# A recurrence's input products regrouped ahead of its chain, and attention weights turned by transposes

**Profile.** How to read it: one execution, slowest core, us unless ns; L and a number is a source line. 1 busy time by engine, 2 the same in 40 slices (tenths; PEclk the granted TensorE clock), 3 DMA queues, 4 the chain that set the end, 5 groups by cost and what they waited for, 6 DMA issues and landing times. The chain is left out here.

```text
span 4546.8 us, 52124 instructions
## 1 busy us (share of the span) xinstructions
PE 3627.6 (80%) x22076; PEld 2156.1 (47%) x22076; DVE 1219.0 (27%) x2348; ACT 656.5 (14%) x1258; POOL 308.9 (7%) x454
## 2 busy tenths in 40 slices
PE   7998688988978877599389998696777499757776
PEld 3767347546533444388333332455667436432222
DVE  2213221322322128663300000123443234220000
ACT  1113001101010102331100000112211112110000
POOL 0000000000000000000101111004542000000000
PEclk9997799989888988799599999796767699879999
DMA  3200132342452100000489997210100201169999
GB/s 120 73 20 1 37 107 65 132 155 77 142 192 92 32 33 20 28 1 33 162 327 395 397 393 287 97 33 15 20 14 13 77 21 63 62 257 404 402 404 360
DMA packets 263547, 632.29 MB, mean 139 GB/s; under 512 B 63748, under 2 KB 114644, under 8 KB 256278
## 3 DMA queue, kind: packets, MB, share of 16 engines
q1 hardware_dynamic: 253270, 605.89, 35.8%
q0 software_dynamic: 10048, 23.07, 2.2%
HBM read 591.03 MB, written 37.90 MB: 138 GB/s over the span
## 5 line engine op out<-in xcount | busy, mean ns | idle before, releaser
L379 PE MATMUL bank<-weights_l,hT_l 128*128 128x512 f32 (+2 forms) x1824 | 603.7, 492 | 26.3 <-DMA weights_l<-in_w_in 19.8
L379 PEld LDWEIGHTS bank<-weights_l,hT_l 128*128 128x128 f32 x1824 | 385.5, 215 | 239.8 <-issue 171.9
L375 PE MATMUL bank<-hT_l,weights_l 128*128 128x512 f32 (+1 forms) x928 | 328.5, 517 | 38.4 <-DMA weights_l<-in_w_in 23.9
L1731 PE MATMUL bank<-expert_weights_l,expert_tokensT_l 128*32 128x512 f32 x3072 | 337.9, 596 | 11.8 <-DMA expert_weights_l<-in_moe_w 10.1
L1931 PE MATMUL bank<-expert_weights_l,expert_tokensT_l 128*64 128x512 f32 x1024 | 238.8, 611 | 90.8 <-DMA expert_weights_l<-in_moe_w 89.7
L375 PEld LDWEIGHTS bank<-hT_l,weights_l 128*128 128x128 f32 x928 | 178.8, 193 | 186.9 <-issue 163.7
L1241 PE MATMUL bank<-hT_l,gate_weights_r 128*128 128x512 f32 x384 | 212.8, 706 | 23.0 <-DMA gate_weights_r<-in_w_in 23.0
L1731 PEld LDWEIGHTS bank<-expert_weights_l,expert_tokensT_l 128*32 128x32 f32 x3072 | 107.5, 110 | 228.1 <-issue 227.2
L1614 POOL DMA_INDIRECT expert_rows_l<-normed_rows,row_numbers_l x16 | 15.4, 960 | 2763.9 <-DVE row_numbers_l L1610 2759.6
L1931 PEld LDWEIGHTS bank<-expert_weights_l,expert_tokensT_l 128*64 128x64 f32 x1024 | 77.8, 139 | 241.5 <-issue 177.4
L1766 PE MATMUL bank<-expert_weights_l,rows 128*32 128x512 f32 x1536 | 167.9, 592 | 0.9 <-ACT rows L1806 0.9
(11 more groups left out here) (456 smaller groups left out, 4727.3 us busy)
## 6 DMA issues: line engine op xcount, KB each, us to landing
expert_weights_l<-in_moe_w SPq DMA_DIRECT2D x192, 2048.0 KB, 25.1
ada_weights_r<-in_ada_w SPq DMA_DIRECT2D x48, 1024.0 KB, 5.0
weights_l<-in_w_in SPq DMA_DIRECT2D x10, 2048.0 KB, 7.6
weights_l<-in_w_in SPq DMA_DIRECT2D x16, 1024.0 KB, 5.3
gate_weights_r<-in_w_in SPq DMA_DIRECT2D x12, 1024.0 KB, 6.4
weights_l<-in_od_w_in SPq DMA_DIRECT2D x7, 1024.0 KB, 5.2
gate<-gate_rows_r SPq DMA_DIRECT2D x24, 256.0 KB, 2.4
weights_l<-in_ev_w_in SPq DMA_DIRECT2D x3, 2048.0 KB, 10.2
```

What stands on the lines that cost most here:

```text
L375: ins = pe.matmul(bank[:n, :m], w_sb[:, k, s:s + n], xT[:, k, t:t + m], start=k == 0, stop=k == kt - 1)
L379: ins = pe.matmul(bank[:rows_of_tile(x), :n], x, w_sb[:, k, :n], start=k == 0, stop=k == kt - 1)
L1731: return pe.matmul(bank[q * STRIP:(q + 1) * STRIP, :], xs[:, k, e, g * STRIP:(g + 1) * STRIP], w[:, j, h * HALF:(h + 1) * HALF], start=k = ...
```

**Old kernel.**

- median of 3 executions: 4556.31 us (4549.44 to 4567.61)
- the profiled execution, its own time: 4548.57 us
- its span: 4546.8 us
- TensorE matmul busy: 3627.6 us, 80%
- TensorE weight load busy: 2156.1 us, 47%
- VectorE busy: 1219.0 us, 27%
- ScalarE busy: 656.5 us, 14%
- GpSimd busy: 308.9 us, 7%
- mean granted TensorE clock: 0.883

**Computes.**

```python
def dense_attention(q, k, v):
    scale = q.shape[-1] ** -0.5
    s = jnp.einsum('bqhd,bkhd->bhqk', q, k).astype(jnp.float32) * scale
    p = jax.nn.softmax(s, -1).astype(v.dtype)
    return jnp.einsum('bhqk,bkhd->bqhd', p, v)

def wkv7_step(S, inp):
    r, w, k, v, a, b = inp
    sa = jnp.einsum('bhvk,bhk->bhv', S, a)
    S = S * w[:, :, None, :] + sa[..., None] * b[:, :, None, :] + v[..., None] * k[:, :, None, :]
    return S, jnp.einsum('bhvk,bhk->bhv', S, r)

def rwkv_mixer(u, uc, ...):
    ...
    for d in range(2):
        S0 = jnp.zeros((B, RW_HEADS, RW_N, RW_N), jnp.float32)
        S_c, yc_d = direction(cx, d, S0)
        _, yl_d = direction(lat, d, S_c)
    ...

def neighbourhood_attention(q, k, v, k_ctx, v_ctx, rpb):
    ...
        p = jax.nn.softmax(s, -1).astype(v.dtype)
        o = jnp.einsum('bhcij,bicjhd->bchd', p[..., :n_loc].reshape(B, H, GRID_W, kh, kw), v_win)
        return o + jnp.einsum('bhcn,bnhd->bchd', p[..., n_loc:], v_ctx)
```

**Modification.** The turning of the attention weights is written as a transpose instruction in place of a matmul by the identity. In the recurrence the four chunks no longer have a bank in turn: chunks 0 and 1 share one PSUM bank, chunks 2 and 3 another, each in a half of its own. `added(j)` now makes the input products of chunks j and j + 2, in turn head by head, all of the first kind for a pair of heads before those of the second. `added(0)` is issued in a turn of its own, `added(1)` after it together with the first step, and the later steps no longer issue input products.

```diff
             for i, (a, b, _) in enumerate(units[n][1][c * 4:c * 4 + 4]):
-                ins = pe.matmul(t_bank[m % 2][:b - a, i * P:i * P + P], s[:, n % R, a:b], core.ident[:, :],
-                                start=True, stop=True)
+                ins = pe.transpose(t_bank[m % 2][:b - a, i * P:i * P + P], s[:, n % R, a:b], core.ident[:, :])
             ins.then_inc(t_filled.sem, t_filled.one())
...
+    def place(i, p):
+        return slice((i % 2 * RCT + p) * RN, (i % 2 * RCT + p + 1) * RN)
+
...
-    def added(i):
-
-        if i >= 2:
-            pe.wait_ge(emptied.sem, v0 + i - 1)
-        r, bank = rows(i), s_bank[i % 2]
-        for h, (e, m, p) in enumerate(at):
-            n, o = slice(h * RN, h * RN + RN), slice(p * RN, p * RN + RN)
-            pe.matmul(bank[e:e + RN, o], bn[r, n], B[r, m, RN:], start=h < 2, stop=False, skip_group_check=True)
-            pe.matmul(bank[e:e + RN, o], kn[r, n], vnat[r, tt, n], start=False, stop=False, skip_group_check=True)
+    def added(j):
+
+        for p in range(RCT):
+            for kind in range(2):
+                for e in range(2):
+                    h = 2 * p + e
+                    n = slice(h * RN, h * RN + RN)
+                    for i in (j, j + 2):
+                        r = rows(i)
+                        out = s_bank[i // 2][e * RN:e * RN + RN, place(i, p)]
+                        if kind == 0:
+                            pe.matmul(out, bn[r, n], B[r, place_of(h), RN:], start=j == 0 and p == 0, stop=False,
+                                      skip_group_check=True)
+                        else:
+                            ins = pe.matmul(out, kn[r, n], vnat[r, tt, n], start=False, stop=False, skip_group_check=True)
+        return ins
 
     def stepped(i):
 
         if i:
             pe.wait_ge(emptied.sem, v0 + i)
         for h, (e, m, p) in enumerate(at):
-            o = slice(p * RN, p * RN + RN)
-            ins = pe.matmul(s_bank[i % 2][e:e + RN, o], phi[e:e + RN, i, o], S[e:e + RN, i, p, :],
+            ins = pe.matmul(s_bank[i // 2][e:e + RN, place(i, p)], phi[e:e + RN, i, p * RN:p * RN + RN], S[e:e + RN, i, p, :],
                             start=False, stop=True, skip_group_check=True)
         ins.then_inc(filled.sem, filled.one())
-        dve.wait_ge(filled.sem, f0 + i + 1)
+        dve.wait_ge(filled.sem, f0 + i + 2)
         cc = i if d == 0 else NCH - 1 - i
-        dve.tensor_tensor(S[:, (i + 1) % NCH], s_bank[i % 2][:, 0:RCT * RN].rearrange("p (c n) -> p c n", n=RN),
+        half = s_bank[i // 2][:, i % 2 * RCT * RN:i % 2 * RCT * RN + RCT * RN]
+        dve.tensor_tensor(S[:, (i + 1) % NCH], half.rearrange("p (c n) -> p c n", n=RN),
                           bc(edge[:, cc], RN), ALU.mult).then_inc(emptied.sem, emptied.one())
...
-    added(0)
-    stepped(0)
+    added(0).then_inc(filled.sem, filled.one())
     if latent:
         within()
+    yield True
+    pe.wait_ge(filled.sem, f0 + 1)
     added(1)
+    stepped(0)
     yield True
     for i in range(1, NCH):
         if latent:
             carried(i - 1)
         stepped(i)
-        if i + 1 < NCH:
-            added(i + 1)
         yield True
...
-    core.emptied_by += [(emptied.sem, emptied.n), (emptied.sem, v0 + NCH - 1), (emptied.sem, v0 + NCH)]
+    core.emptied_by += [(emptied.sem, emptied.n), (emptied.sem, v0 + NCH // 2), (emptied.sem, v0 + NCH)]
```

**Estimate beforehand.** The prediction took TensorE to bound both attentions, and in the recurrence saw it busy 53.88 of 70 us with three lines of work taking turns. It summed 4556 - 50 (attentions) - 40 (recurrence) = 4466 us, range 4430 to 4507.

**After the run.** Change in run time: -1.8%.

The kernel after took 4474.5 us (median of 4, 4472.03 to 4476.85) against 4559.95 us before (median of 4, 4549.44 to 4567.61): a ratio of 0.9819 with a 95% interval of 0.9805 to 0.9833. By that ratio the gain is some 82 us; the two medians lie 85 us apart. The two profiled executions differ by 72 us, 4546.8 us of span before and 4475.0 after; the one before was the fastest of its kernel.

A forecast was written before the change was run, and what follows sets the result against it.

The forecast's parts named there:

- The price of the turning: Both attentions: 352 weight blocks as transposes at 0.12 us each cost 42 us instead of 101.6, 59 less.
- The discount for new waits: Both attentions: of the 59 us saved, 50 count on the path, the rest going to new waits.
- the term of the sum: Both attentions: turning the weights by transposes takes 50 us off the kernel.
- The price of the input products: Recurrence: reordered input products fall from 122 us busy (80 ns a record) to about 47, 75 less.
- the pattern of the transition matrices' products: Recurrence: step matrices' products, neighbours reading different rows and filling different banks, cost 30 ns a record; the new order matches.
- The discount for a bare chain: Recurrence: products moved ahead no longer fill TensorE's time during VectorE's state update, so only 40 of 75 us count.
- The strongest way to be slower: Recurrence: 48 steps each wait for three and a half VectorE operations, about 167 us, giving about 4589 us; slower 0.02.
- The recurrence's 40 us: Recurrence: the part of the 75 us saved on input products that was counted as gain, 40 us.

**Why the total held although its terms were mis-sized.**

**The measured outcome.** The change made the kernel 82 us faster (4474.5 us; ratio 0.9819, 0.9805 to 0.9833), where 90 us and 4466 us had been forecast. There are two main causes, each shown by a run. The transposes alone gave 36 us (4519.73 against 4555.95). In the recurrence the pairing of two chunks gave 30 us: with the whole change but for that pairing the stage took 492.6 us (the kernel 4508.66), and with it 462.6. The placement ahead of the chain gave less and is less certain: 9 us of the stage with the old order (505.0 in place, 495.8 moved ahead) and 16 with the two kinds of product apart (508.5 and 492.6), but only 5 and 11 us of the kernel's median, with intervals that overlap. The products of two chunks, which lie on two row quarters (32 of the 128 rows each) and fill two PSUM banks, now run side by side: at the 1.2 GHz level 8 records leave in the 0.21 us in which 4 left before. The Trainium skill, TensorEngine Tiling (Array Packing), section Key Properties, states that different tiles of the array "can execute LdWeights and Matmul in parallel"; the traces agree, 4 records in 0.21 us without tiles of another row quarter (and bank) and 8 with them.

**The price of the turning was mis-sized.** The forecast took the busy time of the 704 records before, 101.6 us, and priced the 352 transposes at 0.12 us each from another group, to save 59 us. The count was right, 352 records in the trace after. But TensorE's busy time in the two attentions fell by 43 us (155.02 + 97.79 to 130.90 + 78.87), not by 59. The busy time of a group counts its last records to their end, and the next group has started by then. Read from start to start (the time from a record's start to the next one's, less idle time) the turning took 87 us before and 42 after.

**The discount for new waits there was too large.** The forecast took 9 us off for VectorE's work. Idle time of TensorE in the attentions grew by 4 us, where it met a unit whose exponential on ScalarE was not ready:

```profile
1979.63 1.51 PE L2255 MATMUL bank<-kT_l,qT_l 96*128 96x512 f32 x4
1981.75 0.88 PE L2307 MATMUL bank<-identity,scores_l 128*128 128x128 f32 x6 [0.62 <-ACT scores_l L2293]
```

So the step that failed is the term of the sum: 50 us forecast, 36 measured with the transposes alone (39 by the lengths of the two stages in the profiles).

**The price of the input products was mis-sized in the same way, and more.** The forecast summed the busy time of the two products' groups to 122 us, 80 ns a record, and expected 47 us, 30 ns a record, after the pattern of the transition matrices' products. The pattern was the right one to look at. But the two groups take turns every four records and each is counted to the end of its last record, so their sum counts much of the time twice: from start to start they took 65 us before, and 33 after. The work saved was 32 us and not 75. The sums give it away: in the recurrence's 501.6 us before, the busy times of all TensorE groups add up to 449 us, where the engine itself was busy for 374. The Trainium skill, Perfetto Trace Analysis, section Identifying the Most-Contended Engine, states that matmul busy time is not a good measure of how close a kernel is to the hardware's limit, because pipelined instructions look smaller in the trace; summed by group they look larger here, 449 us against 374.

**The discount for a bare chain was wrong.** The forecast kept only 40 of its 75 us, since the products had filled TensorE's time while VectorE made the next state, and VectorE was also preparing the next round. No such wait came. For all 48 steps TensorE sat idle for 1.0 us until VectorE's state:

```profile
L3020 PE MATMUL bank<-states_l,steps_l x768: 217/218/365, 3151.2 to 3523.6; 64*64 64x64 f32 x192
its engine sat idle before it (us, times) until:
  DVE states_l L3026: 1.0, 5
```

The other direction's step and the products that carry the state were enough to cover the update. The strongest way to be slower, 48 steps that each wait for three and a half VectorE operations, did not occur at all. In fact the steps themselves became 9 us shorter from start to start (36.3 to 27.4), which the forecast did not have. Most of that is the clock: 316 of the 768 records of the steps lay at the 1.2 GHz level before and 63 after, and what moved them was not tried. At the old share of the two levels the steps would have become some 3 us shorter, an estimate from the 63 and 36 ns that a record took before at the two levels, and the 57 and 33 ns after. That remainder is about what the neighbours explain. Where a step is followed by products of another tile shape, its last record stands 0.24 us before their first at 1.2 GHz and 0.15 us at 2.4 GHz, every time; where it is followed by the 64-row products that carry the state, 0.10 and 0.05 us. The former holds for 38 of the 48 steps before and for 8 after, which makes 3 to 4 us, an estimate from these rows. The Trainium skill, TensorEngine Tiling (Array Packing), section Key Properties, states that changing the tiling mode drains TensorE; the 0.24 against 0.10 us agrees, though no run isolated it.

**Why the total came out.** The recurrence's 40 us were an oversized saving less a wait that did not come: the stage shortened by 39 us between the two profiles, and between the run with the transposes alone and the whole change the medians differ by 45. Two errors cancelled there, and that the total came so close is luck. Against 4555.95 us before, the attentions fell 14 us short of their 50 and the recurrence gave 5 us more than its 40, which together is the distance between 4466 and 4474.5.

**What to carry to other kernels.**

Before summing the busy times of TensorE's groups, add them up over a stage and compare with the engine's own busy time there; where the sum is larger, price the work by the distance between starts in the timeline instead. Products of a quarter of the rows gain from a neighbour that works on another quarter and another bank: it halved their time here, from 59.9 to 33.3 us, while taking apart the two products of one output gained nothing. Which of the two, the quarter or the bank, is needed was not tried apart. When work is moved out of a chain, look at what else stands between its steps before charging it with waits: here the other direction's step was enough.

**What the runs showed of the hardware that was not expected.**

A product with 32 rows and 64 columns shows the same length in the records (a median of 217 ns before and 218 after) whether it runs beside one of another row quarter or not; only the distance between starts tells, 0.21 us for 4 records or for 8 at the 1.2 GHz level. The order in the program is not the order in the trace: matmuls of the two column halves, issued one after the other, start within 0.06 us of each other, so swapping their order in place changed nothing (64.4 and 64.0 us). And a transposed block of float32 leaves one record where a matmul by the identity leaves two, each with a median of 273 to 275 ns: the transpose is no quicker by the record, it is one record less.
